# The last layer of a two-block network: six of its eight entry tiles and its last product in seven half-size products each

## The diff under test

Tiles 2 and 3 of `dz`, all four of `dgT`, and the last product are computed by one level of Strassen's scheme. `seven_products` gets its operands as arguments and a form with the tokens stationary (`by_token`). VectorE makes the sums of the token blocks (`sums_of_tokens`) and, in place, of each weight tile (`sums_of_tile`), one tile ahead in the entry; ScalarE copies four partial products out (`kept_parts`) and VectorE adds them (`crossed_tile`). The last product goes by column halves `c` in place of token halves: seven products of 8 row blocks, in two halves of the rows. Its sums for `c` = 0 are made after the second and the fourth `pw`, those for `c` = 1 after the last partial product of `c` = 0. The first norm row is finished beside the last products, the second behind them.

```diff
-            def seven_products(name, c):
+            def seven_products(name, half, sums, bufs, by_token=False, first=False):
...
-                t1, t2, t4 = tile_sums[c % 2]
+                t1, t2, t4 = bufs
 
                 def one(label, region, tokens, block, start):
                     if label not in (2, 4):
-                        jobs[name, "up", c, label] = jobs[name, "up", c]
-                    for i in range(2):
+                        jobs[name + (label,)] = jobs[name]
+                    out = regions[region]
+                    if by_token:
                         for k in range(KD // 2):
-                            ins = mm(regions[region][:, i * P:(i + 1) * P], block[:, k, i * P:(i + 1) * P], tokens(k),
-                                     start=(start and (i, k) == (0, 0)),
+                            ins = mm(out, tokens(k), block[:, k, :], start=(start and k == 0),
                                      stop=(k == KD // 2 - 1), skip_group_check=True)
-                    end_late(ins, (name, "up", c, label))
-
-                def part(j, t):
-                    return lambda k: hT_at(KD // 2 * j + k, t)
+                    else:
+                        for i in range(2):
+                            for k in range(KD // 2):
+                                ins = mm(out[:, i * P:(i + 1) * P], block[:, k, i * P:(i + 1) * P], tokens(k),
+                                         start=(start and (i, k) == (0, 0)),
+                                         stop=(k == KD // 2 - 1), skip_group_check=True)
+                    end_late(ins, name + (label,))
 
                 def total(i):
-                    return lambda k: token_sums[:, i, k, :]
-                one(1, "Y", part(0, 0), tile[:, 0:4, 0:256], True)
-                one(2, "W", part(1, 0), tile[:, 4:8, 0:256], True)
...
+                if first:
                     pe.wait_ge(*L.next("token_sums_ready"))
...
             def odd():
                 pairs.next = 0
-                entry(("dz",), ("dT",), lambda t, k: mergedA[:, t, k * P:(k + 1) * P], [512] * 4, "xn_ready")
+                entry(("dz",), ("dT",), lambda t, k: mergedA[:, t, k * P:(k + 1) * P], [512] * 2, "xn_ready")
                 u = big_flat[:, 0:4096].rearrange("p (t n) -> p t n", t=NT)
+                for c in range(2, 4):
+                    seven_products(("dz", c), hT_half, odd_sums, odd_tile_sums[c % 2], by_token=True, first=(c == 2))
                 for c in range(4):
-                    product_T(("dgT", c), lambda k: hT[:, k, :], KD)
+                    seven_products(("dgT", c), hT_half, odd_sums, odd_tile_sums[c % 2])
                 pe.wait_ge(*L.next("window_landed", 16))
-                pe.wait_ge(*emptied((("dz",), 3)))
+                pe.wait_ge(*emptied(("dz", 3)))
...
-                kept = []
-                for t in range(NT):
-                    o = begin(pairs, ("do", t), late=True)
-                    for c in range(2):
-                        jobs["do", t, c] = jobs["do", t]
-                        for k in range(16):
-                            if t == 0 and k % 8 == 0:
-                                kept.append(next_tile())
-                            if (t, c) == (0, 0) and k % 4 == 0:
-                                pe.wait_ge(*emptied(("pw", k // 4)))
-                            s = kept[2 * c + k // 8]
-                            ins = mm(o[:, c, :], odd_T[:, k, t * P:(t + 1) * P],
-                                     weights[:, s, k % 8 * 512:(k % 8 + 1) * 512], start=(k == 0), stop=(k == 15))
-                            if t == 1 and k == 7:
-                                ins.then_inc(sems(f"slot{s}_used"), 1)
-                        end_late(ins, ("do", t, c))
-                        if t == 1:
-                            slot_owed[0] = f"slot{s}_used" if c == 0 else None
+
+                for c in range(2):
+                    banks_of = [begin(pairs, ("do", c), late=True), None, begin(banks, ("do", c, "third"), late=True),
+                                begin(banks, ("do", c, "last"), late=True)]
+                    first, second, third, last = banks_of[0][:, 0, :], banks_of[0][:, 1, :], banks_of[2], banks_of[3]
+                    outs = {1: first[:, 0:256], 2: first[:, 256:512], 6: second[:, 0:256], 5: second[:, 256:512],
+                            3: third[:, 0:256], 7: last[:, 0:256], 4: last[:, 256:512]}
+                    for i, job in ((1, ()), (2, ()), (6, ()), (5, ()), (3, ("third",)), (7, ("last",)), (4, ("last",))):
+                        jobs["do", c, i] = jobs[("do", c) + job]
+                    slots = []
+
+                    def one(i, half):
+
+                        tile = weights[:, slots[half], :].rearrange("p (k n) -> p k n", n=512)
+                        t1, t2, t4 = do_tile_sums[half]
+                        for k in range(4):
+                            k1, k2 = 8 * half + k, 8 * half + 4 + k
+                            a11, a12, a22 = odd_T[:, k1, 0:P], odd_T[:, k2, 0:P], odd_T[:, k2, P:T]
+                            s1, s2, s3, s4 = [do_sums[half][:, x, k, :] for x in range(4)]
+                            tokens, block = {1: (a11, tile[:, k, 0:256]), 2: (a12, tile[:, 4 + k, 0:256]),
+                                             3: (s4, tile[:, 4 + k, 256:512]), 4: (a22, t4[:, k, :]),
+                                             5: (s1, t1[:, k, :]), 6: (s2, t2[:, k, :]), 7: (s3, tile[:, k, 256:512])}[i]
+                            ins = mm(outs[i], tokens, block, start=(i in (1, 6, 3, 7) and half == 0 and k == 0),
+                                     stop=(half == 1 and k == 3), skip_group_check=True)
+                        return ins
+
+                    if c == 0:
+                        for half in range(2):
+                            slots.append(next_tile())
+                            for i in (1, 2, 6, 5, 3, 7, 4):
+                                if i in (1, 2):
+                                    pe.wait_ge(*emptied(("pw", 2 * half + i - 1)))
+                                if i == 6:
+                                    pe.wait_ge(*L.next("do_sums_ready"))
+                                ins = one(i, half)
+                                if half == 1:
+                                    end_late(ins, ("do", c, i))
+                            slot_owed[0] = f"slot{slots[half]}_used"
+                    else:
+                        for i in (1, 2, 6, 5, 3, 7, 4):
+                            for half in range(2):
+                                if i == 1:
+                                    slots.append(next_tile())
+                                if i == 6:
+                                    pe.wait_ge(*L.next("do_sums_ready"))
+                                ins = one(i, half)
+                                if i == 4 and half == 0:
+                                    ins.then_inc(sems(f"slot{slots[half]}_used"), 1)
+                            end_late(ins, ("do", c, i))
...
+            def sums_of_tokens(src, dst):
+
+                a11, a12, a21, a22 = [src[:, 4 * j:4 * j + 4, t * P:(t + 1) * P] for t in range(NT) for j in range(2)]
+                s1, s2, s3, s4 = [dst[:, i, :, :] for i in range(4)]
                 link(ve.tensor_tensor(s1, a21, a22, ALU.add))
                 link(ve.tensor_tensor(s2, s1, a11, ALU.subtract))
                 ve.tensor_tensor(s3, a11, a21, ALU.subtract)
-                ve.tensor_tensor(s4, a12, s2, ALU.subtract).then_inc(sems("token_sums_ready"), 1)
-                L.passed("token_sums_ready")
-
-            def sums_of_tile(c):
-
-                n = first_ffn_tile + c
-                ve.wait_ge(*L.at(f"slot{n % NSLOT}_landed", 16 * (n // NSLOT + 1)))
-                tile = weights[:, n % NSLOT, :].rearrange("p (k n) -> p k n", n=512)
+                return ve.tensor_tensor(s4, a12, s2, ALU.subtract)
+
+            def sums_of_tile(at, bufs, done="sums_ready"):
+
+                s, landed = at
+                ve.wait_ge(*L.at(f"slot{s}_landed", 16 * landed))
+                tile = weights[:, s, :].rearrange("p (k n) -> p k n", n=512)
                 b11, b12 = tile[:, 0:4, 0:256], tile[:, 0:4, 256:512]
                 b21, b22 = tile[:, 4:8, 0:256], tile[:, 4:8, 256:512]
-                t1, t2, t4 = tile_sums[c % 2]
+                t1, t2, t4 = bufs
                 link(ve.tensor_tensor(t1, b12, b11, ALU.subtract))
                 ve.tensor_tensor(b12, b22, b12, ALU.subtract)
                 link(ve.tensor_tensor(t2, b22, t1, ALU.subtract))
-                ve.tensor_tensor(t4, b21, t2, ALU.subtract).then_inc(sems("sums_ready"), 1)
-                ve.wait_ge(*L.next("sums_ready"))
+                ve.tensor_tensor(t4, b21, t2, ALU.subtract).then_inc(sems(done), 1)
+                ve.wait_ge(*L.next(done))
+
+            def crossed_tile(name, kept, dest, ahead=lambda: None):
+
+                o, free = bank(name)
```

(206 more changed lines are left out.)

## The program it belongs to

```python
def rmsnorm(x, gain):
    xf = x.astype(jnp.float32)
    y = xf * lax.rsqrt(jnp.mean(xf * xf, axis=-1, keepdims=True) + RMS_EPS)
    return (y * gain.astype(jnp.float32)).astype(x.dtype)

def odd_mixer(h, w_in, pool_w, pool_scale, w_out):   # w_in 1024 x 4096, w_out 2048 x 1024
    u, gate = jnp.split(h @ w_in, [POOL_WIDTH], axis=-1)          # POOL_WIDTH 2048
    y = multiscale_pool(u, pool_w, pool_scale)   # 4 groups of 512: trailing means, a 512 x 512 product, a scale
    return (y * jax.nn.silu(gate)) @ w_out

# the last layer of second_block
x = x + rmsnorm(odd_mixer(rmsnorm(x, pre_norm[1]), ...), post_norm[1])
```

## Baseline

| what | value |
|---|---|
| median of three runs | 2198.94 us (2198.59 to 2198.97) |
| the profiled execution, its own time | 2197.76 us |
| its span in the trace | 2196.0 us |
| granted TensorE clock, mean | 0.992 |
| TensorE (PE) busy | 2135.4 us, 97% of the span |
| VectorE (DVE) busy | 609.6 us, 28% |
| ScalarE (ACT) busy | 285.9 us, 13% |
| chain that ended last, by engine | PE 95%, DVE 2%, DMA 1%, ACT 1% |

### Profiler output for the unedited kernel

How to read it: one execution, slowest core, us unless ns; L and a number is a source line. 1 busy time by engine, 2 the same in 40 slices (tenths; PEclk the granted TensorE clock), 3 DMA queues, 4 the chain that set the end, 5 groups by cost and what they waited for, 6 DMA issues and landing times.

```text
span 2196.0 us, 28345 instructions
## 1 busy us (share of the span) xinstructions
PE 2135.4 (97%) x12800; PEld 1211.3 (55%) x12800; DVE 609.6 (28%) x1190; ACT 285.9 (13%) x607; POOL 64.9 (3%) x70
## 2 busy tenths in 40 slices
PE   7999999999999999989999999999999899999998
PEld 3887665997468766753333324333333544854883
DVE  2413212456631241141101002001000498331021
ACT  1242001111113310110000000000000133420000
POOL 0000000000000000000000000000000035000000
PEclk9999999999999999989999999999999999999999
DMA  7523532544334245056999997899999732235240
GB/s 285 220 77 148 197 133 89 200 162 165 136 133 184 84 173 205 1 211 241 399 384 399 393 403 312 324 385 401 383 405 397 293 115 109 103 124 220 77 154 19
DMA packets 37996, 485.47 MB, mean 221 GB/s; under 512 B 4288, under 2 KB 4320, under 8 KB 6768
## 3 DMA queue, kind: packets, MB, share of 16 engines
q1 hardware_dynamic: 34544, 465.70, 53.2%
q0 software_dynamic: 3328, 17.90, 2.0%
HBM read 482.53 MB, written 1.05 MB: 220 GB/s over the span
## 4 chain that ended last, share of the span: by engine, by line
PE 95%; DVE 2%; DMA 1%; ACT 1%; issue 0%; DVEq 0%; SPq 0%
PE bank L352 49%; PE pair L352 46%; DMA weights<-in_w_in 0%; DVE att L1465 0%; DMA weights<-in_moe_down 0%; DMA norm_par<-in_norms 0%; DVE hT L1465 0%; ACT hT L2407 0%; DVE att L2183 0%; ACT big L2391 0%; DVE stats L1517 0%; DVE h L1526 0%; DVE big L1465 0%; DVE h L1524 0%; DVE big L2165 0%
## 5 line engine op out<-in xcount | busy, mean ns | idle before, releaser
L352 PE MATMUL bank<-weights,att 128*32 128x512 f32 (+1 forms) x4228 | 459.6, 593 | 0.0
L352 PEld LDWEIGHTS bank<-weights,att 128*32 128x32 f32 (+1 forms) x4228 | 135.8, 110 | 307.4 <-issue 307.4
L352 PE MATMUL pair<-weights,big 128*32 128x512 f32 (+1 forms) x1718 | 289.9, 592 | 2.3 <-issue 2.2
L352 PE MATMUL bank<-hT,weights 128*128 128x256 f32 (+1 forms) x1104 | 231.3, 368 | 0.0
L352 PEld LDWEIGHTS bank<-hT,weights 128*128 128x128 f32 x1104 | 197.1, 190 | 31.5 <-issue 8.0
L352 PE MATMUL pair<-hT,weights 128*128 128x256 f32 (+1 forms) x1168 | 201.6, 334 | 4.8 <-DVE hT L1465 3.9
L352 PEld LDWEIGHTS pair<-weights,big 128*32 128x32 f32 (+1 forms) x1718 | 105.6, 124 | 174.8 <-issue 174.3
L352 PEld LDWEIGHTS pair<-hT,weights 128*128 128x128 f32 x1168 | 182.4, 192 | 23.6 <-DVE hT L1465 4.4
L352 PE MATMUL pair<-weights,hT 128*128 128x512 f32 (+1 forms) x448 | 191.3, 588 | 3.2 <-DMA weights<-in_w_in 1.7
L1860 DVE TENSOR_TENSOR big<-head_gain,bank 128x256 f32<-128x256 f32 x66 | 27.8, 421 | 423.9 <-ACT head_gain L2554 423.9
L352 PEld LDWEIGHTS pair<-weights,hT 128*128 128x128 f32 x448 | 85.6, 192 | 104.7 <-issue 101.0
(11 more groups left out here) (350 smaller groups left out, 1646.0 us busy)
## 6 DMA issues: line engine op xcount, KB each, us to landing
weights<-in_moe_up SPq DMA_DIRECT2D x88, 2048.0 KB, 11.5
weights<-in_moe_down SPq DMA_DIRECT2D x40, 2048.0 KB, 11.0
weights<-in_w_in SPq DMA_DIRECT2D x18, 2048.0 KB, 8.2
weights<-in_ffn_up SPq DMA_DIRECT2D x11, 2048.0 KB, 7.3
weights<-in_even_in SPq DMA_DIRECT2D x10, 2048.0 KB, 8.0
weights<-in_mem_wkv SPq DMA_DIRECT2D x8, 2048.0 KB, 7.3
weights<-in_odd_in SPq DMA_DIRECT2D x8, 2048.0 KB, 7.3
norm_par<-in_norms POOLq DMA_DIRECT2D x10, 1024.0 KB, 7.2
```

The lines of the kernel that those rows point to most:

```text
L352: ins = pe.matmul(o, lhsT, rhs, **flags)
```

## Measured

Run time stayed within half a per cent, down by 0.44%.

| what | before | after |
|---|---|---|
| median | 2198.59 us (2197.18 to 2198.97, 5 runs) | 2187.68 us (2184.75 to 2190.72, 5 runs) |
| profiled execution, its own time | 2197.76 us | 2184.75 us |
| its span | 2196.0 us | 2183.0 us |
| its granted TensorE clock, mean | 0.992 | 0.993 |

The ratio is 0.9956, 95% interval 0.9946 to 0.9967: 10.9 us less. From that start to the end of the span it is 200.08 us before and 189.44 us after, 10.6 us less.

The account below looks back on a forecast made before the run. TensorE was taken to bound the last layer; 15.4 us of saved columns less 3.8 us of waiting and longer tail gave net 11.6 us. Forecast 2187.4 us, range 2185.4 to 2190.0.

Parts of the forecast that it names:

- Columns: Last layer, entry and last product: fewer columns streamed by TensorE save 3.4 + 5.1 + 6.9 = 15.4 us.
- The saving in the entry: Six entry tiles, seven half-size products each: 1.7 us saved on each of two tiles, 1.3 on each of four.
- The saving in the last product: Last product: columns fall from 32,768 to 28,672, time from 55.1 to 48.2 us, 6.9 saved.
- Sums hidden in the entry: Entry: four VectorE operations of 1.22 us, 4.9 us per tile, run a tile ahead and cost nothing.
- the strongest way to lose: Entry: VectorE held by copies and additions, 4.9 us open at six tiles, 29.4 us lost; slower given 0.02.
- the slower rate: Entry tiles with weights stationary: 128-column matmuls at 1.75 ns per column, 12.5 us a tile.
- Wait in the last product: Second column half: second set of sums there after 11.1 us, wanted by TensorE at 8.6, 2.5 us of waiting.
- Longer end: Kernel's end: three additions of 0.42 us stand before the statistics, 1.3 us more tail.

## Review

### Why the time came out near the forecast, and which step missed

The main cause of the measured 10.9 us is that TensorE, which bounds the layer, streams fewer columns in the six entry tiles: with them alone changed the kernel gained 8.0 us in the median and 8.5 us in the trace of the layer, and with one of the seven products done twice in these tiles, all vector work kept, the gain was gone (2199.17 us against 2197.05 for the kernel before; the entry took 98.79 us instead of 88.20).

- **Columns, forecast 15.4 us.** The saving in the entry was forecast at 8.5 us, from a rate per column with a slower one for 128-column matmuls; it came to 96.72 - 88.20 = 8.5 us. (The forecast read the 352 records of the old entry as 112 matmuls; they are 176, 48 of 512 columns and 128 of 256, which stream the same 57,344 columns, so the rate stands.) The saving in the last product was forecast at 6.9 us and came to 6.6 us once no wait stood in it. With eight products in the new form the entry is 2.1 us slower than the old one (98.79 against 96.72): that is the price of the narrower matmuls in the four tiles with the weights stationary, and the forecast had it in the slower rate.
- **Sums hidden in the entry.** The forecast took 4.9 us of sums per tile as hidden, and named their standing open, at 2217 us, as the strongest way to lose. The trace has no wait of TensorE on them in the entry; such a tile took 12.51 us, seven products of 1.79 us each.
- **Wait in the last product, forecast 2.5 us.** TensorE waited 2.68 us for the second set of sums of the weight tiles. With the first set made early, in buffers of its own, the wait was gone and the kernel took 2182.50 us, 14.6 less than the kernel before.
- **Longer end, forecast 1.3 us.** From TensorE's end to the end of the span it took 1.5 us more: three additions, and a scaling that takes 0.70 us of the chain where it took 0.60.
- **The step that missed: the wait priced by its own length.** The forecast counted it as 2.5 us and nothing more. With the last product alone changed, the kernel gained 0.1 us, where the forecast's terms leave 3.1 (6.9 - 2.5 - 1.3); its trace shows the granted clock at 0.50 behind the wait, and the 24 records that followed took 7.13 us where they took 5.45 in the trace of the whole change, which kept the full clock behind the same wait. Without the wait the last product alone gained 5.7 us, and the clock stayed at 1.00. Between medians the wait cost the whole change 5.2 to 5.8 us: 2187.68 and 2188.33 us against 2182.50 without it. In the whole change itself no trace caught the fall, but both traces fell on its shortest executions. The mean granted clock of 30 executions with the wait is 0.9913, that of 20 without it 0.9926, and besides the three traced with the full clock none of the 30 reaches 0.993: most executions of the change likely have such a fall, but where it lies in them was not seen.

The Trainium skill, page "TensorE: Matmul & The Clock Gate", Part 1, says that a monitor of the engine's recent activity grants it the full or half the clock, and that this monitor runs free of the kernel, so that one program is caught differently from run to run. The traces here agree as far as they go: one wait of 2.68 us, the clock halved behind it in one trace and full in three.

In sum the layer gave 10.6 us in a trace that kept the full clock (15.1 of columns, less 2.7, 1.5 and 0.3, the last in the 24 records behind the wait) where 11.6 were forecast. The median lies 0.3 us from the forecast time, and part of that nearness is luck. The kernel before took 2198.94 us where the forecast started and 2198.59 in the comparison, but 2197.05 and 2197.35 us when it was timed again; timed again beside the latter, the change took 2188.33 us, a gain of 9.0 us, and 11.6 less than 2197.35 would have been 2185.7. Of the 2.6 us between these two, 1.0 is what the trace already lacked, and the other 1.6 are near the 1.7 us that the fall of the clock cost where it was seen. Executions of one kernel differ by several microseconds, and the two profiled ones reached the layer 2.4 us apart, ahead of anything that the change does.

### What to carry to other kernels

Where TensorE bounds a stage without gaps, price such a scheme by the columns that it streams, at the rate of the very matmul form (128 columns cost 1.75 ns each here, 256 cost 1.69), and count apart each set of sums that can't be made a tile ahead. A short wait of TensorE in a dense stage may cost more than its length, because the clock can fall behind it: here 2.68 us of waiting cost over 5 us between medians, and buffers that let the sums start earlier removed both. Compare a stage from its own start to its own end, as the work ahead of it can move by more than the term in question.

### What the runs showed of the hardware

In four traces TensorE waited 2.68 us in an otherwise dense stream of matmuls. In one of them, with the last product alone changed, the granted clock then read 0.72 from 2170 to 2171 us, 0.50 to 2173 and 0.57 to 2174, and 24 records took 7.13 instead of 5.45 us, 1.7 more. The fall came after TensorE had resumed, at 2169.73 us. In the other three, each the shortest execution of its run, the clock stayed at 1.00. Over whole executions the mean granted clock was 0.9913 in the kernels with this wait (30 executions) and 0.9926 in those with part or all of the change but without it (20).

A 32-bit matmul of 128 moving columns cost 1.75 ns per column in the entry, one of 256 columns 1.69.
